# Half of an output product placed between the two sums of a layer norm, a second input load issued earlier, and four scalings instead of three on ScalarE

### What is the reference?

```python
h = rmsnorm(x, norm1_g)
q, k, v, a, gate = split(h @ w_in)                 # 1024 -> 5 blocks of 512
att = stick_breaking_attention(q, k, v, caches)    # 8 heads of 64: 512 channels
c = depthwise_conv31(a * sigmoid(gate))            # 512 channels
c = silu(layernorm(c))                             # over the 512 channels
x = x + concat([att, c]) @ w_out                   # 1024 x 1024
# product-key experts: per row 8 heads x 16 picks of 16384 experts
h2 = rmsnorm(x, norm2_g)
coef = softmax(top_s) * gelu(peer_u[eidx] . h2)
x = x + sum(coef * peer_v[eidx])
```

### Which lines change?

The second x tile of the first pass is loaded right after the first, ahead of the parameters and of the weights. The layer norm's two sums on TensorE write banks 6 and 7 instead of 1 and 2, and the first four chunks of every output product of the pass are issued between them; the other four chunks stay where the whole product was. In a quad ScalarE scales all four matrices, and VectorE makes all four with one instruction.

```diff
-BY_ACT = 3
+BY_ACT = 4
@@ sync engine
                 if kind == "setup":
                     load_x(xusers[0])
+                    load_x(xusers[1])
                     load_params()
                     load_late_params()
                 elif kind == "norm":
-                    if it != xusers[0] and it not in early_x:
+                    if it not in xusers[:2] and it not in early_x:
                         load_x(it)
@@ TensorE, ln(p)
-                    ins = pe.matmul(bank(1)[:, 0:t], mean_ones[:, :], mixT[:, CC + c, 0:t], start=(c == 0),
+                    ins = pe.matmul(bank(6)[:, 0:t], mean_ones[:, :], mixT[:, CC + c, 0:t], start=(c == 0),
                                     stop=(c == CC - 1))
                 ins.then_inc(ln_mm, 1)
+                pe.wait_ge(att_ev, unit(p, att_units(p) - 1))
+                for half in range(2):
+                    for u in PASSES[p]:
+                        out_part(p, u, half, range(CC))
                 pe.wait_ge(ln_act, 7 * p + 1)
                 for c in range(CC):
-                    ins = pe.matmul(bank(2)[:, 0:t], mean_ones[:, :], lnsq[:, c, 0:t], start=(c == 0),
+                    ins = pe.matmul(bank(7)[:, 0:t], mean_ones[:, :], lnsq[:, c, 0:t], start=(c == 0),
                                     stop=(c == CC - 1))
                 ins.then_inc(ln_mm, 1)
 
-            def out_mms(it, half):
-
-                _, p, u = it
+            def out_part(p, u, half, channels):
+
                 ts = slot_in_pass[u][1]
                 wn = p * WPP + 5 + half
                 wait_weights(pe, wn)
-                for c in range(DC):
-                    ins = pe.matmul(bank(2 * ts + half), by_pass(mflat, p)[:, c, ts * P:(ts + 1) * P], wslot(wn)[:, c, :],
-                                    start=(c == 0), stop=(c == DC - 1))
-                ins.then_inc((out_half_mm, out_mm)[half], 1)
+                for c in channels:
+                    ins = pe.matmul(bank(2 * ts + half), by_pass(mflat, p)[:, c, ts * P:(ts + 1) * P],
+                                    wslot(wn)[:, c, :], start=(c == 0), stop=(c == DC - 1), skip_group_check=True)
+                return ins
+
+            def out_mms(it, half):
+
+                _, p, u = it
+                out_part(p, u, half, range(CC, DC)).then_inc((out_half_mm, out_mm)[half], 1)
@@ VectorE, make_quad
                 by_act = BY_ACT if e else 4
-                for t in range(by_act, 4):
-                    v.tensor_scalar(y[:, t, :], iota_f[:, :], first[:, t:t + 1], c[:, t:t + 1],
-                                    ALU.is_equal, ALU.mult)
```

More of the change, by code:

```diff
@@ L1432, in ln @@
                 use("exp ln")
-                then(nc.scalar.activation(lnr[:, 0:t], bank(2)[:, 0:t], ACT.Ln, bias=eps_t[:, 0:1]))
+                then(nc.scalar.activation(lnr[:, 0:t], bank(7)[:, 0:t], ACT.Ln, bias=eps_t[:, 0:1]))
                 nc.scalar.activation(lnr[:, 0:t], lnr[:, 0:t], ACT.Exp, scale=-0.5).then_inc(ln_act, 1)
@@ L1757, in ln @@
                 dve.wait_ge(ln_mm, 2 * p + 1)
-                v.tensor_tensor(c4, c4, bank(1)[:, 0:t].unsqueeze(1).to_broadcast([P, CC, t]),
+                v.tensor_tensor(c4, c4, bank(6)[:, 0:t].unsqueeze(1).to_broadcast([P, CC, t]),
                                 ALU.subtract).then_inc(ln_dve, 1)
```

### What does the profiler show before the change?

The page is one execution under the profiler, slowest core; times in us unless marked ns, Lnnn a source line. Parts: engine busy times, 40 slices in busy tenths (PEclk is TensorE's granted clock), DMA queues, the critical chain, the costliest instruction groups (busy, mean ns, idle before and its releaser), DMA issues.

```text
span 2294.1 us, 18549 instructions
## 1 busy us (share of the span) xinstructions
PE 1812.2 (79%) x5999; PEld 1253.6 (55%) x5999; DVE 1582.9 (69%) x3419; ACT 448.0 (20%) x1071; POOL 899.5 (39%) x787
## 2 busy tenths in 40 slices
PE   5969872978778787542346999999996599999999
PEld 2445731456656344322245666666665566666666
DVE  0562889867586667999989655665649976666665
ACT  1231020122223112324755000000007610000000
POOL 0000036534344543542445644444422254444442
PEclk9959985967777899775567999999998799999999
DMA  4503447996765586554556999999992489999998
GB/s 154 183 0 132 144 179 263 319 285 207 237 218 173 200 337 220 169 182 135 184 166 202 404 409 409 409 409 409 409 369 99 140 330 409 409 409 409 410 409 335
DMA packets 229801, 623.83 MB, mean 272 GB/s; under 512 B 62591, under 2 KB 71059, under 8 KB 229696
## 3 DMA queue, kind: packets, MB, share of 16 engines
q0 software_dynamic: 110592, 402.70, 47.5%
q1 hardware_dynamic: 118248, 216.79, 25.9%
q10 hardware_dynamic: 864, 3.15, 0.3%
HBM read 611.75 MB, written 11.04 MB: 271 GB/s over the span
## 4 chain that ended last, share of the span: by engine, by line
PE 44%; DVE 17%; ACT 3%; POOL 1%; issue 1%; DMA 1%; ACTq 0%; SPq 0%; DVEq 0%; PEldq 0%
PE ps L1235 39%; DVE rows L1874 6%; PE ps L1221 3%; PE ps L1184 2%; DVE arena L1911 1%; DVE arena L1905 1%; ACT arena L1544 1%; POOL rows L930 1%; ACT arena L1532 1%; DVE arena L1924 1%; DVE h_rows L1905 1%; DVE arena L1909 1%; DVE arena L1789 0%; DVE arena L1796 0%; DVE h_rows L1911 0%
## 5 line engine op out<-in xcount | busy, mean ns | idle before, releaser
L930 POOL DMA_INDIRECT rows<-in_peer_u_dram,idx x640 | 771.5, 1205 | 1236.7 <-DVE dots L1874 813.6
L1874 DVE CUSTOM_DVE_ANT_0 rows<-rows,h_rows 128x1024 f32<-128x1024 f32 x640 | 764.5, 1223 | 274.5 <-DMA rows<-in_peer_u_dram,idx 270.8
L1235 PE MATMUL ps<-arena 128*128 128x512 f32 x2048 | 884.0, 595 | 9.3 <-DMA arena<-in_peer_v_dram 6.7
L1235 PEld LDWEIGHTS ps<-arena 128*128 128x128 f32 x2048 | 605.0, 296 | 286.7 <-issue 12.0
L1221 PE MATMUL ps<-arena 128*128 128x128 f32 x768 | 146.5, 355 | 226.8 <-ACT arena L1544 226.2
L1221 PEld LDWEIGHTS ps<-arena 128*128 128x128 f32 x768 | 130.2, 258 | 242.0 <-issue 236.3
L1924 DVE SCALAR_TENSOR_TENSOR arena<-rows,dots,arena 128x1024 f32<-128x1024 f32 x128 | 164.4, 1284 | 87.3 <-DMA rows<-in_peer_v_dram,idx 86.7
L994 PE MATMUL ps<-arena 128*128 128x512 f32 x400 | 181.8, 614 | 13.2 <-DVE gates L1858 11.8
L930 POOL DMA_INDIRECT rows<-in_peer_v_dram,idx x128 | 123.9, 968 | 129.8 <-DVE arena L1924 112.3
L1184 PE MATMUL ps<-arena 128*128 128x256 f32 (+1 forms) x512 | 154.2, 458 | 2.3 <-ACT arena L1463 2.3
L994 PEld LDWEIGHTS ps<-arena 128*128 128x128 f32 x400 | 78.2, 199 | 108.1 <-issue 94.2
(11 more groups left out here) (182 smaller groups left out, 1446.4 us busy)
## 6 DMA issues: line engine op xcount, KB each, us to landing
arena<-in_peer_v_dram SPq DMA_DIRECT2D x256, 512.0 KB, 6.8
arena<-in_w_in_dram SPq DMA_DIRECT2D x10, 2048.0 KB, 10.3
arena<-in_peer_wq_dram SPq DMA_DIRECT2D x8, 2048.0 KB, 9.8
rows<-in_peer_u_dram,idx POOLq DMA_INDIRECT x640, 9.5
arena<-in_w_out_dram SPq DMA_DIRECT2D x4, 2048.0 KB, 10.0
arena<-in_cache_k_dram SPq DMA_DIRECT2D x64, 128.0 KB, 7.1
arena<-in_cache_v_dram SPq DMA_DIRECT2D x32, 256.0 KB, 5.1
arena<-in_x_prompt_dram SPq DMA_DIRECT2D x8, 512.0 KB, 5.1
```

The lines of the kernel that those rows point to most:

```text
L930: nc.gpsimd.indirect_dma_start(rows[:, (row + k) % SLOTS, :], None, table[0], bass.IndirectOffsetOnAxis(ap=idx[:, n * GRP + k:n * GRP + k ...
L1235: ins = pe.matmul(bank(2 * s + half), coefs[:, s, :, i], vring[:, n % VRING, 512 * half:512 * (half + 1)], start=(i == 0), stop=False, ski ...
L1874: v.tensor_tensor_reduce(rows[:, r % SLOTS, :], rows[:, r % SLOTS, :], h_rows[:, e % 2, :], 1.0, 0.0, ALU.mult, ALU.add, dots[:, n * GRP + ...
```

### How long did it take before?

| engine | busy us | share of the span |
|---|---|---|
| TensorE matmul (PE) | 1812.2 | 79% |
| TensorE weight load (PEld) | 1253.6 | 55% |
| VectorE (DVE) | 1582.9 | 69% |
| GpSimd (POOL) | 899.5 | 39% |
| ScalarE (ACT) | 448.0 | 20% |

### What was predicted before the run?

It took TensorE's data wait to bound the start, VectorE's fixed order the second-pass norm and ScalarE the last build: 2291.5 - 11.5 - 2 + 15 + 13 = 2306 us. Forecast 2305 us, range 2287 to 2317.

### Did it help?

Slower: a run takes 0.55% more time than it did.

| | median us | lowest to highest | runs |
|---|---|---|---|
| before | 2293.8 | 2286.97 to 2303.67 | 6 |
| changed | 2307.6 | 2302.82 to 2308.67 | 6 |

The changed kernel takes 1.0055 times as long (95% interval 1.0034 to 1.0076), that is 13.8 us more by the medians. The profiled execution's span is 2306.4 us, 12.3 us more than before.

A forecast was written before the change was run, and what follows sets the result against it.

The forecast's parts named there:

- the three causes: Whole kernel: early x load minus 11.5 us, VectorE finishing the second-pass norm later plus 15, fourth ScalarE scaling plus 13.
- the gain at the start: Kernel start: second x tile arrives before the parameters, projections begin about 17 to 18 us instead of 29.28, minus 11.5 us.
- the cost of the build: Last coefficient build, 64 quads: a fourth scaling adds about 0.3 us to ScalarE's full turn, less catching up, plus 13 us.
- The layer norm, second pass: Second-pass norm: VectorE finishes some 16 us later, with 20 expert dot products behind it before the residual add, plus 15 us.
- The layer norm, first pass: First-pass norm: no expert work stands behind it, idle moved under the product gains about 2 us.
- The earlier build: Earlier coefficient build, broken up by expert work every four quads: the fourth scaling costs about 0.

### Why was the prediction right?

The forecast was 2305 us (range 2287 to 2317), slower by over 0.5%; 2307.6 us were measured, 13.8 us or 0.55% above the kernel before. The direction, the time and the three causes held; the gain at the start and the cost of the build were sized too high, by 1.9 and 2.4 us. Whether the change is above or below 0.5% is not settled: the interval is 0.34 to 0.76%.

The slowdown is two losses less one gain. Half of the output product between the norm's two sums keeps VectorE idle, and a fourth scaling makes ScalarE the slowest engine of a quad; the early load gives part of it back. By the traces the norm is the larger loss (13.2 against 10.6 us), which the run times do not separate: with the attention half between the two sums as the only change the kernel took 2305.64 us (11.4 us slower, ratio 1.0058), with the fourth scaling on ScalarE as the only change 2303.0 us (8.8 us slower, ratio 1.0048), and with the early x load as the only change 2284.67 us (9.5 us faster, ratio 0.9961).

**The layer norm, second pass.** It was said that the half of the product takes some 22 us where TensorE had been idle for only 3.77 us, that VectorE would leave the norm some 16 us later, and that 20 dot products stand behind it in VectorE's fixed order, ahead of the first residual add: plus 15 us. Measured: 20.76 us for the half, the second sum 1.4 us shorter, the norm 15.3 us longer (32.87 against 17.58 us from subtraction to last step), and the lead over the kernel before down by 13.2 us at the first residual add. Two runs show the mechanism. With the half moved behind the second sum, and all else as in the change, the norm took 19.0 us and the kernel 2287.77 us, 6.9 us less than before. With twelve of the twenty dot products done in VectorE's wait, while the norm stayed as late as in the changed kernel, it took 2293.47 us. So the loss is neither the split nor the lateness of the norm for TensorE, but VectorE idle with gathered rows at hand.

It was also said that the add waits for the dot products and not for TensorE. In the kernel before this holds by some 5 us in its profile, and not in others: with the early load alone and with the fourth scaling alone the dot products were done 2.62 and 2.48 us before the add, which came 30.6 us after TensorE had begun the product in both (799.28 - 768.64 and 807.83 - 777.21), against 35.5 us in the kernel before (813.95 - 778.50). The profile does not name what the add waited for there; the equal distances suggest TensorE. In the changed kernel the dot products do hold it: it came 33.4 us after TensorE began the second half of the product (814.61 - 781.23), and 17.0 us after that once twelve dot products were done ahead (799.54 - 782.59). So the size of 15 us is in part luck: seen from the kernel with the early load alone, the lead of 2.7 us at the subtraction (749.15 - 746.43) turns into a lag of 15.3 us at the add (814.61 - 799.28), a loss of 18.0 us instead of 13.2.

The Trainium skill says in "PSUM — Partial Sum Buffer", section "Engine vs sequencer instructions", that the queues of ScalarE, VectorE and GpSimd are strict first in, first out. The trace agrees: VectorE's dot products do not pass the multiplication that waits 22.26 us, though rows for ten of them had landed (right behind the norm ten run without a wait, 781.04 to 792.50 us), until the program itself puts them ahead.

**The layer norm, first pass.** Forecast 2 us of gain. The lead over the kernel before was 9.5 us at the norm's subtraction (148.33 against 157.83 us) and 12.0 us at the first search of the keys (207.70 against 219.69 us): 2.5 us gained. No expert work stands behind this norm.

**The scaling.** Forecast: ScalarE already fills its turn of 1.36 us in the second build, a fourth scaling adds 0.3 us, VectorE's 0.1 us in return is worth nothing there; plus 13 us. Measured: 1.65 us from quad to quad, the build 145.1 us instead of 134.5, plus 10.6 us. The turn before was 1.36 and 1.42 us by turns, 1.39 on average, so the step is 0.26 us, or 17 us for 64 quads; the build lost 6 us less than that, about what the forecast had taken off for what ScalarE catches up beside the expert groups (64 times 0.3 is 19, less 6). The term that was sized too high is the step. With the fourth matrix left unscaled and nothing else altered the build took 133.7 us and the kernel 2295.84 us. The earlier build had been put at about 0: from the first residual add to the first stream of peer_v the changed kernel took 455.0 us, against 453.3 in the kernel before and 454.5 in that with the early load alone, which builds as before. That is 0.5 to 1.7 us.

The Trainium skill gives in "ScalarE: Activation LUTs", section "What ACT_TABLE_LOAD costs", a time for such an instruction with one per-partition operand, about 280 ns plus 0.833 ns for each element of a row, and an overlap of about 93 ns between neighbours; an estimate from that page for 128 elements is 0.29 us for each one more. The trace agrees: three scalings take 0.99 us, four 1.28 us.

**The start.** Forecast 11.5 us of gain, with projections from 17 to 18 us. Measured 9.6 us: they begin at 19.68 us, after 5.36 us of waiting for the first weights, which land later than assumed. That was the step that missed; the rows read gave no landing time of the first weights. Nothing took the lead back: in the kernel with the early load alone it was 9.85 us at the subtraction of the second pass, and by the medians 9.5 us at the end.

The sum by these sizes, from the traces of the two kernels: -9.6 and -2.5, then +13.2 for the second norm up to the first residual add (the lead fell from 12.6 us to -0.7), +10.6 for the second build and about +0.6 for the rest, is +12.3 us of span. The forecast's own sum was +14.5 us. The total came closer than its parts, by luck: gain and losses were both put too high, and the 2291.5 us that it started from were 2.3 us under the median of the six runs.

### What carries over to other kernels?

Before work of one engine is put into another's wait, ask who waits for what is behind it: half a product between two short steps of a norm cost VectorE 15 us more of idle time (22.26 instead of 6.96 us) to fill 4 us of TensorE's; the wait one step later, 12 us long, took the same work at no cost and turned the change from 0.55% slower to 0.39% faster. In a pipeline of engines with three slots, count the turn of each before moving an instruction: the engine that gives it up gains nothing if it was not the only one at its limit, and the one that takes it pays in full, here 0.26 us for each of 64 quads less what is made up at the breaks. A gain at the start of such a chain is kept to the end when everything behind it is in fixed order, and can hide half of a loss; the parts must be timed one by one.

### What did the runs show of the hardware?

VectorE needs 1.21 us for the pairs of a quad when nothing holds it back (three starts at 1789.78, 1790.99 and 1792.20 us in the changed kernel), against 1.36 before (1802.19 to 1803.55 us), and still the quads came every 1.39 us once the fourth scaling was gone. ScalarE's scalings and copies then follow each other without a gap (1790.05, 1790.96, 1791.44 us; busy 13.88 of 13.88 us over ten quads). But each copy also begins just as TensorE ends a quad (1799.51 + 1.13 = 1800.64, the copy at 1800.68 us), and in the kernel before some turns of ScalarE took only 1.36 us. Which of the two sets the 1.39 us is not shown.

The time from the end of the norm to the first residual add in the second pass was 37.4 us in the profile of the kernel before and 32.6 us in those of the kernels with the early load alone and with the scaling alone, which do the same there. The difference lies in waits for gathered rows (one of 3.85 us in the profile before, where the add follows the last dot product at once). So up to 5 us of a difference at one place of two single profiles can be the pace of the gathers; no run here tells what sets it. Against the kernel with the early load alone the changed kernel is 15.3 us late at that add (814.61 against 799.28 us) and 15.8 us at the start of the first stream (1269.64 against 1253.82 us).

The second sum of the norm, eight instructions of the same shape, took 4.12 us before at a granted clock of 0.67, 2.74 us right behind the attention half at 1.00 (TensorE's level of 2.4 GHz; it had been busy at 1.00 for the 20.6 us ahead), and 5.49 us at 0.50 (1.2 GHz) in the kernel that has the half behind it. TensorE had been idle for 3.77 us ahead of the first and for 3.36 us ahead of the last, so the shorter idle time had the slower sum; no run here tells why.
